# A two-layer trunk on eight cores: a new order of the first pieces, the second residual half biased in the attention steps, and two late buffers moved

**Profiler page.** How to read it: one execution, slowest core, us unless ns; L and a number is a source line. 1 busy time by engine, 2 the same in 40 slices (tenths; PEclk the granted TensorE clock), 3 DMA queues, 4 the chain that set the end, 5 groups by cost and what they waited for, 6 DMA issues and landing times.

```text
span 1013.8 us, 17809 instructions; the slowest of 8 cores (995.0 to 1013.8 us)
## 1 busy us (share of the span) xinstructions
PE 893.2 (88%) x5635; PEld 480.5 (47%) x5695; DVE 538.5 (53%) x980; ACT 459.1 (45%) x941; POOL 234.6 (23%) x220
## 2 busy tenths in 40 slices
PE   1758999999969999999999999989959999989965
PEld 1334555555534444444444444445535565554422
DVE  3454766565545555555544444444326555277767
ACT  4242422222225655555555555543323344567453
POOL 3000010000010322222100000003636466144493
PEclk9888999999979999999999999999979999999988
DMA  9990059910034443343211111195685754653735
GB/s 228 234 176 11 2 85 167 173 34 1 1 87 103 153 147 125 125 128 133 87 60 43 42 43 42 47 180 159 180 189 145 194 143 127 168 150 125 229 125 210
DMA packets 64711, 121.73 MB, mean 120 GB/s; under 512 B 6751, under 2 KB 41071, under 8 KB 63437
## 3 DMA queue, kind: packets, MB, share of 16 engines
q1 hardware_dynamic: 51501, 76.28, 24.3%
q0 software_dynamic: 13120, 44.31, 21.8%
HBM read 109.42 MB, written 40.57 MB: 148 GB/s over the span
## 4 chain that ended last, share of the span: by engine, by line
PE 68%; ACT 11%; DVE 7%; issue 6%; DMA 5%; SPq 1%; POOL 1%; ACTq 0%; DVEq 0%; POOLq 0%; another core or an unknown queue 0%
PE ps L674 21%; PE ps L733 12%; PE ps L961 9%; PE ps L809 5%; PE ps L801 5%; PE ps L1008 3%; PE ps L976 3%; PE ps L1032 2%; DMA sb_cc<-ud 1%; DMA sb_rr<-x 1%; ACT sb_om L1180 1%; ACT L1225 1%; DVE sb_hT L1432 1%; ACT sb_xn L1223 1%; DMA sb_rr<-x1d 1%
## 5 line engine op out<-in xcount | busy, mean ns | idle before, releaser
L674 PE MATMUL ps<-sb_hT,sb_Wsc 128*128 128x416 bf16 (+1 forms) x1280 | 234.4, 347 | 22.9 <-DVE sb_hT L1432 22.9
L674 PEld LDWEIGHTS ps<-sb_hT,sb_Wsc 128*128 128x128 bf16 x1280 | 127.6, 100 | 127.0 <-issue 34.4
L733 PE MATMUL ps<-sb_rr,sb_hT 128*128 128x512 bf16 x747 | 173.9, 384 | 1.3 <-issue 0.3
L733 PEld LDWEIGHTS ps<-sb_rr,sb_hT 128*128 128x128 bf16 x768 | 75.0, 99 | 85.9 <-issue 6.4
L961 PE MATMUL ps<-sb_hT,sb_rr 128*128 128x416 bf16 (+1 forms) x640 | 113.0, 338 | 0.7 <-DVE sb_cc L1700 0.7
L618 POOL TENSOR_TENSOR sb_cc<-sb_cc 128x640 bf16<-128x640 f32 x64 | 79.3, 1274 | 98.2 <-PE ps L976 61.1
L961 PEld LDWEIGHTS ps<-sb_hT,sb_rr 128*128 128x128 bf16 x640 | 62.0, 98 | 49.4 <-issue 0.8
L565 POOL DMA_DIRECT2D sb_s0r<-sgla x32 | 22.6, 708 | 238.1 <-DVE sb_yT L1471 140.8
L1223 ACT ACTIVATE sb_xn<-sb_xt 128x1024 bf16<-128x1024 f32 x16 | 16.9, 1057 | 117.8 <-PE ps L834 100.0
L1032 PE MATMUL ps<-sb_rr,sb_cc 128*128 128x512 bf16 x250 | 58.7, 392 | 12.7 <-DVE sb_rr L1775 9.6
L1700 DVE SCALAR_TENSOR_TENSOR sb_cc<-ps,sb_smalls,sb_cc 128x416 bf16<-128x416 f32 (+1 forms) x40 | 37.9, 949 | 51.2 <-ACT sb_cc L1345 51.0
(11 more groups left out here) (249 smaller groups left out, 1339.6 us busy)
## 6 DMA issues: line engine op xcount, KB each, us to landing
sb_rr<-x SPq DMA_DIRECT2D x16, 512.0 KB, 17.1
sb_xt<-x SPq DMA_DIRECT2D x16, 512.0 KB, 4.2
sb_s0r<-sgla POOLq DMA_DIRECT2D x32, 256.0 KB, 3.1
glas<-sb_s0r POOLq DMA_DIRECT2D x32, 256.0 KB, 3.1
x1d<-sb_xt SPq DMA_DIRECT2D x16, 512.0 KB, 2.8
sb_rr<-x1d SPq DMA_DIRECT2D x16, 512.0 KB, 9.3
yd<-sb_cc SPq DMA_DIRECT2D x64, 128.0 KB, 3.6
sb_cc<-yd SPq DMA_DIRECT2D x32, 256.0 KB, 4.1
```

Source lines behind the costliest of these rows:

```text
L674: mm = pe.matmul(bk(key)[:, :n], Wsc[c % 5][:, g, kc, :], hT[:, kc, 416 * b:416 * b + n], start=(kc == 0), stop=(kc == 7))
L733: mm = pe.matmul(bk((nm, t))[:nt(t), :], hT[:, kc, col0(t):col0(t) + nt(t)], WG[nm][:, kc, :], start=(kc == 0), stop=(kc == 7))
```

**Starting point.**

- three runs: 1011.23, 1012.82, 1101.37 us; median 1012.82
- profiled execution, its own time: 1014.85 us
- its span on the slowest core (core 0): 1013.8 us
- other cores: 995.0 to 1010.6 us
- core 0: busy TensorE, VectorE, ScalarE, GpSimd: 893.2, 538.5, 459.1, 234.6 us
- DMA: 121.73 MB, mean 120 GB/s

**Task.**

```python
def trunk(x, s_gla, buf_s, buf_c, ...):
    for layer in range(2):
        h = rmsnorm(x, norm_g[layer])
        if layer == 0:   # gated linear attention | short conv, one output projection
            q, k, v, g, a_low, hb, gate_b, gate_c, z_b = split(h @ w_in_a)
            o, s = gla_mix(q, k, v, logsigmoid(a_low @ w_gate_up + b) / 16, s_gla)   # causal, chunked
            o = rmsnorm(o, gla_norm_g) * silu(g)
            y = gate_b * causal_dwconv3(gate_c * hb) * silu(z_b)
            out = concat(o, y) @ w_out_a
        else:            # Conformer conv module
            a, a_gate, z = split(h @ w_in_c + b_in_c)
            y = causal_dwconv31(a * sigmoid(a_gate))
            y = silu(layernorm(y + b_dw, ln_g, ln_b)) * silu(z)
            out = y @ w_out_c + b_out_c
        x = x + out
    return rmsnorm(x, final_norm_g), new states
```

**Modification.**

- `P1SEQ` has another order: the pieces come in behind the transposes in groups, and `p2.*` after all blocks.
- Rows of tokens 1024 and up get the output bias while they lie in `xt` in stage 2 (`pool_xb`, two GpSimd additions of 128x512 a row, after the row's norm); their store to `x1d` waits for that. For that the bias is loaded into spent places of the state buffers. `pool_row` stays for `xo[0]` to `xo[7]`.
- The store of the last row (t = 15) moves behind the first `X` loads of stage 3.
- In stage 3 the small loads go behind later blocks (`wdT`, `scct` behind block 1, `comb`, `quad` behind block 3), the first eight residual rows come from block 3 on, and `Wz` and `Woc` are issued 16 weight tiles later.
- `ycT` of block 3 has a place of its own in `hT`, and waits for the last z groups in place of the output projection of block 1.
- `xo[8]` to `xo[11]` lie in `hT` too, so all eight late rows are loaded at once, ahead of the stores of block 0, without a bias addition. `fgbc` is loaded two `sp_y` later.

```diff
-P1SEQ = """n0 n1 x0 n2 x1 n3 x2 n4 x3 n5 n6 p0.0 x4 x5 x6 p0.1 m7.9 p1.0 x7 p1.1 m10.12 x8 x9 p0.2 x10 p1.2 x11 x12
-p0.3 m13.16 p1.3 p2.0 x13 p2.1 x14 p2.2 x15 x16 p2.3 p0.4 p1.4 p2.4"""
+P1SEQ = """n0 n1 x0 n2 x1 n3 x2 n4 x3 n5 n6 x4 x5 x6 p0.0 m7.9 p0.1 x7 x8 x9 p1.0 m10.12 p0.2 p1.1 x10 x11 x12 p1.2 m13.16 p0.3 p1.3
+x13 x14 x15 x16 p2.0 p2.1 p2.2 p2.3 p0.4 p1.4 p2.4"""
...
+    hTw = hT[:].rearrange("p k n -> p (k n)").bitcast(F32)
+    xo = [rr[:, i * 1024:(i + 1) * 1024] for i in range(8)] + [hTw[:, 4096 + i * 1024:5120 + i * 1024] for i in range(4)] + [rr[:, i * 1024:(i + 1) * 1024] for i in range(8, 12)]
+    ycT = [v.bitcast(BF16).rearrange("p (c n) -> p c n", c=8) for v in (regY, regB[:, 6144:8192], regY, hTw[:, 0:2048])]
...
+    def sp_x1(t):
+        for n in range(2):
+            sp.wait_ge(*is_read(("out%d" % n, t)))
+        if t >= 8:
+            sp.wait_ge(S("pool_xb"), 2 * (t - 7))
+        sp.dma_start(out=x1d[t * 128:(t + 1) * 128, :], in_=xt[t % 2][:]).then_inc(S("x1_row%d" % (t % 2)), 16)
...
                 if c == 0:
+                    sp_x1(15)
+                if c == 1:
                     sp.dma_start(out=wdT, in_=D["wdT"]).then_inc(S("wdT_in"), 16)
                     sp.dma_start(out=scct, in_=D["scct"]).then_inc(S("scct_in"), 16)
+                if c == 3:
                     sp.dma_start(out=comb, in_=D["c_comb"]).then_inc(S("comb_in"), 16)
                     sp.dma_start(out=quad, in_=D["quad"]).then_inc(S("quad_in"), 16)
...
-                sp.dma_start(out=xo[c], in_=rows(x1d, c // 4, c % 4)).then_inc(xo_in(c)[0], 16)
+                for q in range(max(0, 2 * c - 7), min(8, 2 * c - 5)):
+                    sp.dma_start(out=xo[q], in_=rows(x1d, q // 4, q % 4)).then_inc(xo_in(q)[0], 16)
...
+        sp_y(6)
+        sp_y(7)
+        sp.wait_ge(*is_full(("cz", 31)))
+        sp.wait_ge(*is_full("czs"))
+        for q in range(8, 16):
+            sp.dma_start(out=xo[q], in_=rows(x1d, q // 4, q % 4)).then_inc(S("xo2_in%d" % (q // 12)), 16)
         for p in range(4):
             sp_out(0, p)
...
+        for t in range(8, 13):
+            pool_xb(t)
         for c in range(8):
             if c == 0:
                 pool.wait_ge(*is_full(("q", 15)))
             if c == 2:
+                pool_xb(13)
                 pool.wait_ge(*is_full(("k", 15)))
...
+        pool_xb(14)
+
+    def pool_xb(t):
+        pool.wait_ge(S("dve_xn1"), t + 1)
+        for n in range(2):
+            half = xt[t % 2][:, 512 * n:512 * (n + 1)]
+            pool.tensor_tensor(out=half, in0=half, in1=bobc[:, 512 * n:512 * (n + 1)] if t == 15 else bobp[n], op=ALU.add).then_inc(S("pool_xb"), 1)
...
     def pool_C():
+        pool.wait_ge(S("bobc_in"), 16)
+        pool_xb(15)
...
-            if g == 15:
+            if g == 31:
...
-            if g == 31:
+            if g == 47:
...
-                if c == 0 and b >= 2:
-                    pool.wait_ge(*is_full(("cout", b - 2, 3, 1)))
+                if c == 0 and b == 2:
+                    pool.wait_ge(*is_full(("cout", 0, 3, 1)))
+                if c == 0 and b == 3:
+                    pool.wait_ge(*is_full(("cz", 31)))
+                    pool.wait_ge(*is_full("czs"))
...
-                if b == 3 and c % 2:
-                    pool_row(8 + c // 2)
-        for q in range(12, 16):
-            pool_row(q)
```

More of the change, by code:

```diff
@@ L433, in sp_A @@
         sp.dma_start(out=D["ccs"][:, 0:29, :], in_=D["scc"][:, 1:30, :]).then_inc(S("out_ccs"), 16)
[L434 to L437, removed]
+        for t in range(15):
+            sp_x1(t)
             if t < 14:
@@ L494, in sp_C @@
         sp.dma_start(out=D["ccp"], in_=ccpb).then_inc(S("out_ccs"), 16)
-        sp.wait_ge(S("pool_row"), 8)
-        sp.dma_start(out=fgbc, in_=D["fgbc"]).then_inc(S("fg_in"), 16)
         for L in range(2, 6):
+            if L == 4:
+                sp.wait_ge(S("pool_row"), 8)
+                sp.dma_start(out=fgbc, in_=D["fgbc"]).then_inc(S("fg_in"), 16)
             sp_y(L)
+        sp_y(6)
[4 more added lines that the diff above has]
+            sp.dma_start(out=xo[q], in_=rows(x1d, q // 4, q % 4)).then_inc(S("xo2_in%d" % (q // 12)), 16)
         for p in range(4):
             sp_out(0, p)
[L501 to L504, removed]
-        sp.wait_ge(*is_full(("cz", 31)))
-        sp.wait_ge(*is_full("czs"))
-        sp.dma_start(out=bobc2, in_=D["bobc"]).then_inc(S("bobc_in"), 16)
-        for p in range(4):
-            sp.dma_start(out=xo[12 + p], in_=rows(x1d, 3, p)).then_inc(xo_in(12 + p)[0], 16)
-        for p in range(4):
-            sp.wait_ge(*xo_out(p))
-            sp.dma_start(out=xo[8 + p], in_=rows(x1d, 2, p)).then_inc(xo_in(8 + p)[0], 16)
         for b in range(1, 4):
@@ L522, in sp_C @@
             sp.dma_start(out=rows(D["y"], 3, 3)[:, 512 * n:512 * (n + 1)], in_=xo[15][:, 512 * n:512 * (n + 1)]).then_inc(S("out_last"), 16)
-        for q in range(7, 15):
+        for q in range(8):
             sp.wait_ge(*xo_out(q))
@@ L596, in pool_A @@
                 pool_s0(j + 4)
+        pool.wait_ge(S("s0_dma1"), 32 * 8)
+        pool.wait_ge(S("s0_dma3"), 32 * 8)
+        for n in range(2):
+            pool.dma_start(out=bobp[n], in_=D["bobc"][:, 512 * n:512 * (n + 1)]).then_inc(S("s0_dma%d" % (2 * n + 1)), 16)
+        pool.wait_ge(S("s0_dma1"), 32 * 8 + 16)
+        pool.wait_ge(S("s0_dma3"), 32 * 8 + 16)
+        for t in range(8, 13):
+            pool_xb(t)
         for c in range(8):
@@ L605, in pool_A @@
             pool.dma_start(out=Wab[c], in_=D["w_ab"][c]).then_inc(S("wab_in%d" % c), 16)
+        pool_xb(14)
+    def pool_xb(t):
+        pool.wait_ge(S("dve_xn1"), t + 1)
+        for n in range(2):
+            half = xt[t % 2][:, 512 * n:512 * (n + 1)]
+            pool.tensor_tensor(out=half, in0=half, in1=bobc[:, 512 * n:512 * (n + 1)] if t == 15 else bobp[n], op=ALU.add).then_inc(S("pool_xb"), 1)
     def pool_row(q):
-        pool.wait_ge(S("bobc_in"), 16 if q < 8 else 32)
         pool.wait_ge(*xo_in(q))
-        pool.tensor_tensor(out=xo[q], in0=xo[q], in1=bobc if q < 8 else bobc2, op=ALU.add).then_inc(S("pool_row"), 1)
+        pool.tensor_tensor(out=xo[q], in0=xo[q], in1=bobc, op=ALU.add).then_inc(S("pool_row"), 1)
     def pool_C():
+        pool.wait_ge(S("bobc_in"), 16)
+        pool_xb(15)
         pool.wait_ge(S("wtap_in"), 32)
@@ L629, in pool_C @@
                 pool.dma_start(out=Woc, in_=D["w_oc"]).then_inc(S("woc_in"), 16)
-            if g % 8 == 7 and g > 8:
-                pool_row(g // 8 - 1)
-        pool_row(7)
+            if 39 <= g < 63 and g % 8 == 7:
+                pool_row(g // 8 - 4)
+        for q in range(3, 8):
+            pool_row(q)
         pool.wait_ge(S("out_ccs"), 48)
@@ L1031, in pe_cout @@
         for c in range(8):
-            mm = pe.matmul(bk(key)[:], ycT[b % 2][:, c, 128 * p:128 * (p + 1)], Woc[:, c, n * 512:(n + 1) * 512], start=(c == 0), stop=(c == 7))
+            mm = pe.matmul(bk(key)[:], ycT[b][:, c, 128 * p:128 * (p + 1)], Woc[:, c, n * 512:(n + 1) * 512], start=(c == 0), stop=(c == 7))
         mm.then_inc(*fills(key))
@@ L1771, in dve_add @@
         dve.wait_ge(*is_full(key))
-        if n == 0:
+        if n == 0 and q < 8:
             dve.wait_ge(S("pool_row"), q + 1)
+        if n == 0 and q in (8, 12):
+            dve.wait_ge(S("xo2_in%d" % (q // 12)), 64)
         half = xo[q][:, n * 512:(n + 1) * 512]
```

12 lines of the change are left out of this document (4 added, 8 removed).

**Forecast.** TensorE was busy 893 of 1013.8 us, so gains could come only from its 120 us idle. Core 3, slowest: 1008.1 − 22.5 − 5.8 − 11.4 = 968.4, plus 1.05 outside the span, forecast 970 us; 8-in-10 range 962 to 984.

**Outcome.** New time over old: 0.968, so faster.

The changed kernel is faster: 981.2 us in its profiled execution against 1014.85 before, ratio to before 0.968, 95% interval 0.961 to 0.976. The median of its four timings here is 1002.3 us (before: 1015.2), because in most of them some cores ran at a lower clock; the undisturbed executions, which alone are compared in this text, took 981.2 and 982.0. A later series on another chip gave 976.6 to 980.4. So the time lies inside the range, 962 to 984, and 7 to 12 us above the 970 forecast.

What follows compares the result with a forecast made beforehand.

Steps and rivals of the forecast that it cites:

- Stage 1, −22.5: Stage 1: the new queue order removes most TensorE waits for `hT`; 22.5 us gained, bounds 18 and 24.
- The rival of half the gain: Rival 2, stage 1: the new order gains only half, as loads or norms come late or waits stay; 981 us, chance 0.09.
- a slow start: Stage 1: a TensorE piece after a wait takes longer, 7.52 us for `p0.0` where others take 5.7.
- Stage 2, 0: Stage 2: the added GpSimd additions for seven rows stand on no engine's path; cost 0, bounds 0 and +8 us.
- The rival by the port rule: Rival 3, stage 2: GpSimd's additions hold VectorE through shared ports; up to +17.5 us, 980 at a middle value, chance 0.06.
- Stage 3, first blocks: Stage 3: the wait for `X` goes and GLU products take 148.6 us; −12.8 us on core 0, −5.8 on core 3.
- the 148.6 of core 2: Stage 3: first-to-last time in us of the GLU matmuls on core 2 before the change, where no such wait occurs.
- the old wait: Stage 3: TensorE's 11.4 us for `X` of block 1, core 0. Last blocks: GpSimd's 11.17 us for block 1's output projection.
- The last blocks, −13.0 and −11.4: Last blocks: GpSimd starts block 3's products at once, TensorE runs without break; −13.0 us on core 0, −11.4 on core 3.
- The sum: Whole kernel: core 0 at 965.5 us, core 3 slowest at 968.4; with 1.05 outside the span 969.5, forecast 970.
- Rival 1: Stages 2, 3 and end: late row 15, `X` of block 2 or late rows replace a wait; +5 to +10, 978 us, chance 0.14.

Runs made afterwards that it cites:

- single rows: Changed kernel with the residual rows loaded one per convolution block from block 0 on, as before the change; 971.1 to 975.0 us, ratio 0.955.
- its idle additions: Changed kernel plus four GpSimd additions a row among the fourth block's gated products, written to a buffer nobody reads; 980.0 to 982.9 us.

**Why the prediction was right and where it failed.**

- **Stage 1, −22.5: right.** Core 0 shows 22.5, the mean of the cores 21.7, and the order alone 22.0. In detail small misses met: the first piece started 1.2 us later than forecast, and the waits left were 2.8 us on core 0 and not 6.2. What the forecast calls a slow start is in the trace a stretch at the lower granted clock. The rival of half the gain is out.
- **Stage 2, 0: right.** The stage takes 363.2 us in the mean before and after, rows 8 to 14 keep their times, and leaving the additions out gains nothing. The rival by the port rule was a fair one with the wrong place. The Trainium skill ("SBUF — State Buffer", SBUF: two separate sides) calls the shared ports of VectorE and GpSimd an exclusive lock. The norm of 13.30 us and the product of 5.24 agree with a lock; that page has the lock held for one whole instruction, and here the VectorE operation was held up over five, which the measurement decides. The additions behind `dve_xn1`, where VectorE's next work reads PSUM, cost nothing that the stage shows.
- **Stage 3, first blocks: the step that failed.** "So the stage falls to the 148.6 of core 2": it did on six cores of eight within 0.4 us, not on core 0 (159.5) and core 7 (153.5), and cores 3 and 4 waited 3.1 and 4.3 us for `X` of block 6 behind their last GLU product. `Wz` was weighed only by its deadline ("issued near 767, needed at 844"), not by what it would stand in front of. The time was right: 767 counts on the clock of the kernel before, whose first GLU product comes 20 us later, and `Wz` went out at 748.7. `Woc`, which the change moves along, was not weighed at all. Each of the two puts the gap of one block at 7 to 14 us instead of 2.7; on core 0 the first puts SyncE 2 us late, and the second meets the reads that are late. For the old wait the prediction named two things, the loads ahead of the write and `Wz` beside the reads. The small loads alone give gaps of up to 9.4 us and no wait; with `Wz` beside the larger ones (both weight loads early) the gap is 12.8 to 17.5 us, with waits of 1.0 to 6.5. So, as far as these runs show, it took both, and the change moved one of the two to where it could do the same. The Trainium skill ("DMA: Bandwidth & Descriptors", Issuing engines are not separate DMA queues) says that loads started by different engines run on the same 16 DMA engines and interleave; the gap of 11.0 us beside GpSimd's load agrees.
- **The last blocks, −13.0 and −11.4: right, with one part of the cause unsaid.** Core 0 gained 11.9 and core 3 10.6; the stretch took 42.05 us where 41.8 was forecast. The forecast gave all of it to the early start of GpSimd. By the runs that start gives 10.3 of 11.2 us by itself. What the forecast didn't say is that the old wait was so dear only because four row additions stood behind it: without them it costs 5.0.
- **The sum.** Core 0: 965.5, and 10.9 for `X` of block 5, 2.6 in stage 2 (spread between cores), 1.1 in the last blocks: 980.1, as measured. Core 0 stayed the slowest, not core 3. The forecast of 970 was missed; the time is inside the range because the range reached into the rivals.
- **Rival 1** ("late rows or a late `X` take a wait's place", 978) is what happened, at blocks 4 to 6, none of the places it named. Its 0.14 was too little: the trace of before already had such gaps without a wait (on core 2, 10.6 us in block 2 beside `Wz` and 9.1 in block 4 beside `Woc`), and the change kept both loads.

The fastest versions are the two that lighten the stretch of blocks 3 to 6: small loads in block 0, 973.0 us, and single rows, 973.0 us, 4.5% below the kernel before and nearly 8 us below the changed kernel with its idle additions on the same chip. Whether both together give more was not tried. Whether a core waits at block 5 goes by how far its reads stand ahead of `Woc`, with the line near 3 us; what puts a core on one side is open. A late SyncE alone isn't it: on core 7 of the changed kernel `ud` of block 5 went out 24.8 us after the last, and the reads still stood 4.3 us ahead of `Woc`, which was itself later there (791.3) behind a wait of TensorE of 3.5 us at block 4.

**What to carry to other kernels.**

A wait that a bulk load causes moves with the load. Before moving it, follow the queue for two blocks behind its new place: a block that stays hidden can still make the next one late. And when two costs sit on one engine, undo them one by one and together; here 5.0 and 0.9 made 11.2.

**What the runs showed of the hardware.**

GpSimd can hold up a VectorE operation that reads SBUF alone for a whole run of its instructions, not for one: 13.30 us in place of 1.27 beside an unbroken run of additions, 5.24 in place of 0.65 beside builds, a DMA issue and an addition. In the changed kernel, beside GpSimd work with gaps, the norm took at most 2.2 us and the product at most 1.4. In the kernel with the new order alone one core of eight had it, and ended 13 us behind the next; in the one with the weights in pieces all eight had it, 5.21 to 5.25 us.
